# One-hots turned one item ahead of their combine, and a loop bound loaded inside the loop before

## Chip, cores and metric

One core of one Trainium2 chip runs the whole kernel. The metric is the device time in microseconds, the median over runs; beside it stands one profiled execution, from whose trace all rows come.

## What is computed

One layer of a streaming encoder: a token mixer (attention and a gated recurrence) and then a mixture of experts, for 256 tokens of width 1024. The change touches the second half alone, which the reference writes as follows (cut):

```python
top_logit, top_e = lax.top_k(logits, 4)            # 4 of 32 experts for each of 256 tokens
gate = jax.nn.softmax(top_logit, axis=-1)
...
def expert_block(args):                            # a block of tokens of one expert
    hu = t_pad[tok] @ w_up[e] + b_up[e]            # 1024 -> 2048
    x_glu = jnp.minimum(hu[:, 0::2], 7.0)
    x_lin = jnp.clip(hu[:, 1::2], -7.0, 7.0)
    act = x_glu * jax.nn.sigmoid(1.702 * x_glu) * (x_lin + 1.0)
    return act @ w_down[e] + b_down[e]             # 1024 -> 1024
...
y = jax.ops.segment_sum(rows * w_rows[:, None], row_token, num_segments=N + 1)[:N]
```

Everything is float32. The weights of the 32 experts are 12 MB each, and all of them are read.

## The kernel before

The five engines have an instruction stream each, written out by hand, and are tied together by semaphores. After the mixer (about the first 330 us) comes the expert loop. The tokens of an expert are cut into **items** of up to 32 tokens (`CAP`); this input has 53 items for 32 experts, so most experts have one item and some have two to five. The experts stand in an order `p` = 0 to 31; a table `tab` in SBUF holds the first item of each, and each engine reads it at run time, as the number of items is data.

**Weights.** SP loads each expert as 12 pieces of 1 MB, 8 of `w_up` and 4 of `w_down`, into a ring of 20 slots (line L440). Ahead of a load into a used slot it waits until the piece that lay there has served every item of its expert (`slot_used`). So SP runs at most some 20 MB ahead and then waits for TensorE.

**TensorE**, for each expert, runs two loops over its items. The up loop does, for item i: `up` (bias L1052, then 64 matmul records on 8 slots, L1059), `gather(i + 1)` (L1004: picks the next item's tokens by a one-hot), `turn_gathered(i + 1)` (L1012: two transposes, after ACT has copied the gathered tokens, L694), and `turn_act(i)` (L1067: two transposes, after DVE has finished the activation). After that loop `end_of(p + 1)` loads the next expert's end from `tab` into a register (L1092). For p = 0 `zero_y` (L1020) opens the accumulators of y in PSUM; for p = 1 `biases` (L1042) adds the down biases. The down loop does, for item i: `combine(i - 1)` (L1032: scatters the rows of the item before, weighted by its gates, into y; it needs `rows` and `ohgT`), `down(i)` (L1078, 64 matmul records on 4 slots; it needs `actT`), and `turn_hot(i)` (L1087: two transposes of the gated one-hot `ohg` into half of PSUM bank 5). One more `combine` follows the last expert.

**DVE**, for each expert: a first loop `activate(i)` (the compare for the gather, L1471; the activation; the copy of the turned tokens, L1494), a second loop `gated_hot(i)`: compare (L1471), multiply by the gates (L1500, gives `ohg`), wait for `turn_hot(i)`, copy the transposed one-hot from bank 5 to `ohgT` (L1505).

**ACT** copies the gathered tokens (L694), computes the sigmoid (L698), copies the turned activations to `actT` or keeps them (L712, L719), and in the second loop copies the rows of `down` from PSUM (`copy_rows`, L703) and then the kept activations of the next item to `actT` (L726). **POOL** picks one bias selector per expert (L515).

`ohgT_ready` is counted once by POOL's first fill of `ohgT` and then by each copy; `comb_done` counts the combines; `act_stored` counts the activations that have been copied.

Of the kernel before, what the change touches and what calls it, by code (L numbers as in the profile page):

```python
# [29 lines left out]
E = 32  # L30
# [29 lines left out]
def hybrid_block(nc, x, c, w_ada, b_ada, g_pre_mix, g_post_mix, w_in, b_in, w_conv, b_conv, w_rg_a, b_rg_a,  # L60
                 w_rg_x, b_rg_x, lru_lambda, attn_sinks, w_br_attn, w_br_lru, w_mix_out, g_pre_moe, g_post_moe,
                 w_router, b_router, w_up, b_up, w_down, b_down, out):
    with ExitStack() as ctx:
# [246 lines left out]
        act_stored = sem("act_stored")  # L310
# [5 lines left out]
        ohgT_ready = sem("ohgT_ready")  # L316
# [11 lines left out]
        comb_done = sem("comb_done")  # L328
# [415 lines left out]
        def _(pe):  # L744
# [254 lines left out]
            def gather(i):  # L999

                pe.wait_ge(oh_ready, i + 1)
                for h in range(TH):
                    for c in range(4):
                        ins = pe.matmul(gathered[32 * c:32 * c + 32, :], oh[:, h, :], u2[:, h, 256 * c:256 * c + 256],  # L1004
                                        start=(h == 0), stop=(h == TH - 1), tile_position=(0, 32 * c))
                ins.then_inc(gather_done, 1)

            def turn_gathered(i):

                pe.wait_ge(xg_copied, i + 1)  # L1010
                for b in range(2):
                    ins = pe.transpose(turned[:, P * b:P * b + P], xg_tok[:, P * b:P * b + P], ident[:, :])  # L1012
                ins.then_inc(xgT_done, 1)
# [69 lines left out]

            def turn_hot(i):
                pe.wait_ge(ohg_ready, i + 1)
                for h in range(TH):
                    ins = pe.transpose(hot_turned[:, P * h:P * h + P], ohg[:, h, :], ident[:, :])  # L1087
                ins.then_inc(ohgT_done, 1)

            def end_of(p):  # L1090

                return pe.value_load(tab[0:1, p + 1:p + 2], min_val=1, max_val=ITEMS - 1)  # L1092

            pe.wait_ge(tab_ready, 1)
            first, end = 0, end_of(0)
# [4 lines left out]
            for p in range(E):  # L1100
                with pe.Fori(first, end) as i:
                    up(i, p)
                    gather(i + 1)
                    turn_gathered(i + 1)
                    pe.wait_ge(ohgT_ready, first + 1)
                    turn_act(i)
                following = end_of(p + 1) if p < E - 1 else None
                if p == 0:
                    zero_y()
                if p == 1:  # L1110
                    biases()
                with pe.Fori(first, end) as i:
                    combine(i - 1).then_inc(comb_done, 1)
                    down(i, p)
                    pe.wait_ge(act_stored, end)
                    turn_hot(i)
                first, end = end, following
            combine(first - 1).then_inc(yacc_done, 1)
            for n, (at, kept, _) in enumerate(gate2_rows):
# [5 lines left out]
        def _(v):  # L1125
# [370 lines left out]
            def gated_hot(i):  # L1496

                same_slot(ohg_h, i).then_inc(ohg_half, 1)
                v.wait_ge(ohg_half, i + 1)
                v.tensor_tensor(ohg.rearrange("p h (r s) -> p h r s", r=4),  # L1500
                                ohg_h.rearrange("p h (o s) -> p h o s", o=1).to_broadcast([P, TH, 4, CAP]),
                                gate_item[:, :, bass.ds(i, 1)].rearrange("p h (o u) -> p h o u", o=1)
                                .to_broadcast([P, TH, 4, CAP]), ALU.mult).then_inc(ohg_ready, 1)
                v.wait_ge(ohgT_done, i + 1)
                v.tensor_copy(ohgT, bank[5][:, 256:512]).then_inc(ohgT_ready, 1)  # L1505

            with v.Fori(0, E) as p:
                first, end = items_at(v, p)
                with v.Fori(first, end) as i:
                    activate(i)  # L1510
                with v.Fori(first, end) as i:
                    gated_hot(i)

            v.wait_ge(gate2_done, 1)
            link(v.tensor_copy(gate2_b, gate2_ps[:, :, :].rearrange("p b n -> p (b n)")))
# [38 lines left out]
```

## Time and profile before

| | us |
|---|---|
| median of three runs | 1344.1 |
| lowest and highest of them | 1343.85, 1346.0 |
| the profiled execution, its own time | 1346.66 |
| its span, first to last instruction | 1343.4 |
| TensorE busy (matmuls) | 1135.1 (84% of the span) |
| VectorE busy | 378.1 (28%) |
| ScalarE busy | 256.7 (19%) |
| GpSimd busy | 48.5 (4%) |
| read from HBM | 465.76 MB |

The page gives each engine's busy time, then the span in 40 slices of some 33.6 us, with the share of time that the DMA engines were busy in tenths, and then the chain of work that ended last, by engine. Busy shares are means over very different stages here, so the trace is read by stretches: the table by windows first, then SP's issues, and then single hand-overs in the timeline. In the timeline a row is: start, length, engine, line, operation, what is written and read, shape, number of instructions, and in brackets the idle time of the engine before it with what ended that.

### The profile page before, as it was taken

How to read it: one execution, taken by the hardware profiler on the slowest of the kernel's cores; microseconds unless marked ns; L12 is line 12 of the kernel's file. 1: busy time of each engine (PE TensorE's matmuls, PEld its weight loads, DVE VectorE, ACT ScalarE, POOL GpSimd, SP SyncE). 2: the span in 40 equal slices, each digit the busy share in tenths (PEclk: the TensorE clock that was granted, in tenths of full speed). 3: DMA queues.
4: the chain of work that ended last, by engine and by line, in shares of the span. 5: the costliest groups of instructions: out<-in, count | busy, mean ns of one | idle time of the engine just before them, and what ended most of it. 6: DMA issues, size and time to landing. Idle time of an engine off the chain costs nothing.

```text
span 1343.4 us, 26930 instructions
## 1 busy us (share of the span) xinstructions
PE 1135.1 (84%) x10507; PEld 559.9 (42%) x10507; DVE 378.1 (28%) x880; ACT 256.7 (19%) x548; POOL 48.5 (4%) x114
## 2 busy tenths in 40 slices
PE   3999989997989786788988798988687897878986
PEld 1887768864443241232433234332131432324332
DVE  1467677645121121111111021211011211212213
ACT  1217754112111111011111011111011110101112
POOL 3000001040000000000000000000000000000000
PEclk9999999997898898798999799988797997979988
DMA  9975445644799999999899986899999999998996
GB/s 374 319 274 224 177 159 187 230 162 164 295 378 416 417 417 418 417 417 418 325 418 417 416 331 250 365 418 417 417 416 416 417 418 417 417 418 346 369 417 279
DMA packets 96049, 468.94 MB, mean 349 GB/s; under 512 B 8494, under 2 KB 9752, under 8 KB 60104
## 3 DMA queue, kind: packets, MB, share of 16 engines
q1 hardware_dynamic: 93584, 465.60, 86.0%
q10 hardware_dynamic: 2024, 1.72, 0.4%
q8 instruction: 56, 0.92, 0.3%
q0 software_dynamic: 368, 0.57, 0.2%
q14 instruction: 17, 0.14, 0.0%
HBM read 465.76 MB, written 2.10 MB: 348 GB/s over the span
## 4 chain that ended last, share of the span: by engine, by line
PE 42%; SPq 27%; DMA 19%; DVE 7%; issue 4%; ACT 1%; POOLq 0%; POOL 0%; DVEq 0%; ACTq 0%
SPq L440 26%; DMA store<-in_w_up_dram 15%; PE gate_ps L1059 12%; PE y_ps L813 9%; PE bank L1078 6%; PE y_ps L901 4%; PE y_ps L1032 2%; PE y_ps L933 2%; DMA store<-in_w_ada_dram 2%; DMA store<-in_w_down_dram 2%; PE bank L1004 1%; PE gate_ps L1052 1%; PE gate_ps L1067 1%; DVE mod_add L1489 1%; DVE mod_add L1492 1%
## 5 line engine op out<-in xcount | busy, mean ns | idle before, releaser
L1059 PE MATMUL gate_ps<-store,mod_add 128*32 128x512 f32 x3392 | 437.1, 653 | 77.9 <-DMA store<-in_w_up_dram 77.8
L1059 PEld LDWEIGHTS gate_ps<-store,mod_add 128*32 128x32 f32 x3392 | 110.5, 114 | 360.1 <-DMA store<-in_w_up_dram 178.3
L1078 PE MATMUL bank<-store,mod_add 128*32 128x256 f32 x3392 | 204.7, 393 | 6.2 <-DMA store<-in_w_down_dram 6.1
L813 PE MATMUL y_ps<-store 128*128 128x256 f32 x656 | 148.7, 384 | 2.5 <-PE y_ps L813 1.5
L1485 DVE TENSOR_SCALAR mod_add<-gate_ps 128x256 f32<-128x256 f32 x53 | 22.5, 424 | 451.3 <-PE gate_ps L1059 451.3
L1078 PEld LDWEIGHTS bank<-store,mod_add 128*32 128x32 f32 x3392 | 106.0, 113 | 98.5 <-issue 28.9
L813 PEld LDWEIGHTS y_ps<-store 128*128 128x128 f32 x656 | 123.9, 192 | 23.8 <-issue 7.5
L698 ACT ACTIVATE mod_add<-mod_add 128x256 f32<-128x256 f32 x53 | 22.1, 417 | 460.4 <-DVE mod_add L1485 460.4
L1505 DVE COPY kz<-gate_ps 128x256 f32<-128x256 f32 x53 | 22.5, 424 | 292.0 <-PE gate_ps L1087 292.0
L1032 PE MATMUL y_ps<-pT,kz 32*128 32x256 f32 x864 | 64.9, 414 | 37.4 <-issue 23.2
L703 ACT ACTIVATE pT<-bank 128x256 f32<-128x256 f32 x53 | 20.3, 383 | 289.9 <-PE bank L1078 289.9
L1004 PE MATMUL bank<-page_g,sc 128*32 128x256 f32 x864 | 65.0, 419 | 0.7 <-DVE sc L1471 0.7
L1032 PEld LDWEIGHTS y_ps<-pT,kz 32*128 32x128 f32 x864 | 43.2, 189 | 49.5 <-issue 31.4
L1004 PEld LDWEIGHTS bank<-page_g,sc 128*32 128x32 f32 x864 | 31.9, 121 | 49.5 <-issue 39.7
L698 ACT ACT_TABLE_LOAD x32 | 41.1, 1283 | 41.7 <-issue 41.7
L1012 PE MATMUL bank<-ident,pT 128*128 128x128 f32 x108 | 24.2, 306 | 26.7 <-ACT pT L694 26.7
L515 POOL CAST sc<-item_sel 96x32 bf16 (+1 forms) x32 | 6.6, 206 | 989.3 <-PE gate_ps L1059 961.0
L1471 DVE TENSOR_TENSOR sc<-kz,pos_item 128x64 f32<-128x64 f32 x107 | 24.1, 225 | 53.3 <-issue 53.3
L1012 PEld LDWEIGHTS bank<-ident,pT 128*128 128x128 f32 x108 | 11.1, 144 | 55.1 <-ACT pT L694 54.9
L901 PE MATMUL y_ps<-store 128*128 128x256 f32 x128 | 28.1, 380 | 1.0 <-ACT store L591 0.7
L901 PE MATMUL y_ps<-page_g,store 128*128 128x256 f32 x128 | 28.1, 380 | 0.3 <-PE y_ps L901 0.3
L933 PE MATMUL y_ps<-store 128*128 128x512 f32 x64 | 27.7, 594 | 0.0
(329 smaller groups left out, 851.0 us busy)
## 6 DMA issues: line engine op xcount, KB each, us to landing
store<-in_w_up_dram SPq DMA_DIRECT2D x256, 1024.0 KB, 20.4
store<-in_w_down_dram SPq DMA_DIRECT2D x128, 1024.0 KB, 23.2
store<-in_w_ada_dram SPq DMA_DIRECT2D x12, 2048.0 KB, 12.4
store<-in_w_in_dram SPq DMA_DIRECT2D x10, 2048.0 KB, 9.0
store<-in_w_br_attn_dram SPq DMA_DIRECT2D x2, 2048.0 KB, 7.9
store<-in_w_br_lru_dram SPq DMA_DIRECT2D x2, 2048.0 KB, 8.2
store<-in_w_mix_out_dram SPq DMA_DIRECT2D x2, 2048.0 KB, 8.6
store<-in_x_dram SPq DMA_DIRECT2D x1, 1024.0 KB, 5.4
```

What stands on the lines that cost most here:

```text
L440: sp.dma_start(dst, src).then_inc(w_slot[k], 16)
L698: a.activation(sig, glu, ACT.Sigmoid, scale=ALPHA).then_inc(sig_ready, 1)
L813: ins = pe.matmul(proj[t % 2], w[:, k, :], uT[:, k, :], start=(k == 0), stop=(k == KT - 1))
L901: ins = pe.matmul(proj[q % 2], w[:, k, :], src[:, k, :], start=(k == 0), stop=(k == KT - 1))
L933: ins = pe.matmul(bank[2 * h + cc][:, :], glT[:, k, P * h:P * h + P], w[:, k, :], start=(k == 0), stop=(k == KT - 1))
L1004: ins = pe.matmul(gathered[32 * c:32 * c + 32, :], oh[:, h, :], u2[:, h, 256 * c:256 * c + 256], start=(h == 0), stop=(h == TH - 1), tile_ ...
L1012: ins = pe.transpose(turned[:, P * b:P * b + P], xg_tok[:, P * b:P * b + P], ident[:, :])
L1032: ins = pe.matmul(y_ps[:, r, 256 * h:256 * h + 256], ohgT[part, P * h:P * h + P], rows[part, :], start=False, stop=False, skip_group_check ...
L1059: ins = pe.matmul(hu[32 * c:32 * c + 32, :], xgT[:, k % 2, k // 2, :], ring[:, at, 512 * c:512 * c + 512], start=False, stop=(k == KT - 1) ...
L1078: ins = pe.matmul(dn[32 * r:32 * r + 32, 0:256], actT[:, P * b + 32 * q:P * b + 32 * q + 32], ring[:, at, D * b + 256 * r:D * b + 256 * r ...
L1471: return v.tensor_tensor(dst, iota_s[:, :, :], pos_item[:, :, bass.ds(i, 1)].to_broadcast([P, TH, CAP]), ALU.is_equal)
L1485: v.tensor_scalar(glu, bank[4][:, 0:512:2], LIMIT, None, ALU.min).then_inc(glu_ready, 1)
```

## The change

The one-hot's life is moved one item ahead. `gated_hot` no longer copies; a new `turned_hot(i, end)` does, after waits for the expert's activations (`act_stored`), for the transposes, and for `combine(i - 1)` (which frees `ohgT`). DVE builds the one-hot of item 0 ahead of all loops, and in its second loop copies that of item i and builds that of item i + 1. TensorE turns the one-hot of item 0 behind `zero_y`, and that of item i + 1 after `down(i)`, with a new wait until bank 5 has been copied out. The second edit moves the load of the next expert's end into the up loop, between `gather` and `turn_gathered`, so that it is done once for each item in place of once for each expert.

```diff
             def turn_hot(i):
                 pe.wait_ge(ohg_ready, i + 1)
+                pe.wait_ge(ohgT_ready, i + 1)
                 for h in range(TH):
                     ins = pe.transpose(hot_turned[:, P * h:P * h + P], ohg[:, h, :], ident[:, :])
                 ins.then_inc(ohgT_done, 1)
...
                     up(i, p)
                     gather(i + 1)
+                    if p < E - 1:
+                        following = end_of(p + 1)
                     turn_gathered(i + 1)
                     pe.wait_ge(ohgT_ready, first + 1)
                     turn_act(i)
-                following = end_of(p + 1) if p < E - 1 else None
                 if p == 0:
                     zero_y()
+                    pe.wait_ge(act_stored, end)
+                    turn_hot(0)
                 if p == 1:
                     biases()
                 with pe.Fori(first, end) as i:
                     combine(i - 1).then_inc(comb_done, 1)
                     down(i, p)
                     pe.wait_ge(act_stored, end)
-                    turn_hot(i)
+                    turn_hot(i + 1)
...
                                 .to_broadcast([P, TH, 4, CAP]), ALU.mult).then_inc(ohg_ready, 1)
+
+            def turned_hot(i, end):
+
+                v.wait_ge(act_stored, end)
                 v.wait_ge(ohgT_done, i + 1)
+                v.wait_ge(comb_done, i + 1)
                 v.tensor_copy(ohgT, bank[5][:, 256:512]).then_inc(ohgT_ready, 1)
 
+            gated_hot(0)
             with v.Fori(0, E) as p:
                 first, end = items_at(v, p)
                 with v.Fori(first, end) as i:
                     activate(i)
                 with v.Fori(first, end) as i:
-                    gated_hot(i)
+                    turned_hot(i, end)
+                    gated_hot(i + 1)
```

## Rows read from the trace of the kernel before

**Rows 1.** The page: DMA busy in 40 slices, and the chain by engine.
```profile
DMA  9975445644799999999899986899999999998996
...
PE 42%; SPq 27%; DMA 19%; DVE 7%; issue 4%; ACT 1%; POOLq 0%; POOL 0%; DVEq 0%; ACTq 0%
```

**Rows 2.** Table by stretches: start and end, length, engines' busy time, clock, DMA, GB/s.
```profile
355.00:365.50 10.50, 9.80 (x99) 5.70 (x95) 2.23 (x6) 1.17 (x3) 0.00 (x0) 1.00 0.11 18
...
385.00:388.50 3.50, 3.50 (x68) 2.14 (x65) 0.28 (x1) 0.00 (x0) 0.00 (x0) 1.00 0.36 73
388.50:612.90 224.40, 178.96 (x1801) 65.37 (x1792) 33.22 (x92) 29.06 (x60) 1.66 (x8) 0.88 1.02 416
...
661.00:667.50 6.50, 5.89 (x102) 3.46 (x98) 1.03 (x3) 0.80 (x2) 0.00 (x0) 1.00 0.09 39
...
798.50:807.50 9.00, 8.30 (x84) 3.23 (x80) 2.22 (x6) 1.17 (x3) 0.00 (x0) 1.00 0.12 33
...
828.00:843.00 15.00, 13.49 (x224) 8.01 (x227) 2.81 (x9) 1.88 (x5) 0.00 (x0) 1.00 0.01 2
...
1239.00:1247.00 8.00, 7.39 (x134) 4.25 (x122) 1.03 (x3) 0.80 (x2) 0.00 (x0) 1.00 0.13 26
```

**Rows 3.** Timeline of SP's queue: the first load that ends a standstill.
```profile
387.04 1.20 SPq L440 DMA_DIRECT2D store<-in_w_up_dram  x2
...
806.24 0.38 SPq L440 DMA_DIRECT2D store<-in_w_down_dram  x1
...
842.07 1.20 SPq L440 DMA_DIRECT2D store<-in_w_up_dram  x2
...
1244.95 1.20 SPq L440 DMA_DIRECT2D store<-in_w_up_dram  x2
```

**Rows 4.** Last transposes to combine, twice (timeline), and the load's own record (line L1092).
```profile
814.01 0.41 PE L1067 MATMUL gate_ps<-ident,mod_add 128*128 128x128 f32 x2 [0.15 <-DVE mod_add L1492]
...
815.23 1.75 PE L1032 MATMUL y_ps<-pT,kz 32*128 32x256 f32 x16 [0.82 <-issue]
...
1324.41 0.41 PE L1067 MATMUL gate_ps<-ident,mod_add 128*128 128x128 f32 x2 [0.15 <-DVE mod_add L1492]
...
1324.95 1.15 PE L1032 MATMUL y_ps<-pT,kz 32*128 32x256 f32 x16
...
L1092 PEldq TENSOR_LOAD <-cols x32: 297/302/490, 333.6 to 1303.5; - x32
```

**Rows 5.** Timeline between two items of one expert, and the next item's transposes.
```profile
827.38 0.38 ACT L703 ACTIVATE pT<-bank 128x256 f32<-128x256 f32 x1 [4.91 <-PE bank L1078]
827.72 0.42 DVE L1505 COPY kz<-gate_ps 128x256 f32<-128x256 f32 x1 [4.55 <-PE gate_ps L1087]
...
828.29 1.15 PE L1032 MATMUL y_ps<-pT,kz 32*128 32x256 f32 x16 [0.61 <-DVE kz L1505]
828.45 0.43 DVE L1500 TENSOR_TENSOR sc<-sc,gate_item 128x256 f32<-128x256 f32 x1
...
829.37 3.66 PE L1078 MATMUL bank<-store,mod_add 128*32 128x256 f32 x64
832.96 0.44 PE L1087 MATMUL gate_ps<-ident,sc 128*128 128x128 f32 x2
```

**Rows 6.** Timeline behind a gather: ACT's copy and the transposes that wait for it.
```profile
812.98 0.38 ACT L694 ACTIVATE pT<-bank 128x256 f32<-128x256 f32 x1
813.41 0.20 PEld L1012 LDWEIGHTS bank<-ident,pT 128*128 128x128 f32 x2 [0.97 <-ACT pT L694]
```

**Rows 7.** Timeline of ACT around the last combine.
```profile
1330.79 1.28 ACT L730 ACT_TABLE_LOAD   x1
...
1332.08 0.20 ACT L730 ACTIVATE c_sig<-eps 128x1 f32<-128x1 f32 x1
...
1332.50 1.02 ACT L733 ACTIVATE page_g<-y_ps 128x1024 f32<-128x1024 f32 x1 [0.21 <-PE y_ps L1032]
```

**Rows 8.** Table by stretches: the one stretch at half clock within an expert.
```profile
815.64:819.06 3.42, 3.42 (x39) 1.62 (x34) 0.00 (x0) 0.00 (x0) 0.00 (x0) 0.50 1.06 430
```

## The prediction

> **What bounds the kernel now.** I read the page first: its DMA line by slices and its chain by engine [rows 1]. From slice 10 on, where the expert loop starts (about 336 us), the DMA engines are nearly full, with dips; the chain names TensorE first and the DMA queue second. So two things bound the loop in turn, and the next view must say when. That is the table by stretches [rows 2]. The reader is to see that between 388.5 and 612.9 us the transfers run at 416 GB/s, which is all they give anywhere, and that there are stretches in which they stand almost still: 355 to 365.5, 385 to 388.5, 661 to 667.5, 798.5 to 807.5, 828 to 843 and 1239 to 1247 us, with 2 to 73 GB/s. (A seventh, near 1217 us, is under 2 us.) TensorE is busy for nine tenths of each or more. The weight ring is full there; SP may load again only when TensorE has finished with a slot. Every expert's weights must pass, so the loop lasts as long as its transfers at full rate plus these standstills. **An edit on TensorE is worth what it takes off a standstill, and nothing elsewhere.**
>
> Which TensorE work ends a standstill is read from the queue's issues [rows 3]. At 387.04, 842.07 and 1244.95 us, and alike near 666, the first load issued is one of w_up, into a slot that the last item's `down` of an expert of several items has just given back. The other kind ends in a load of w_down, as at 806.24, released by the last item's `up`. In the timeline the four experts ahead of the first kind have 3, 4, 5 and 4 items, 16 in all. Ahead of each of the last three TensorE had waited for weights, so its lead starts anew there, and what is saved inside the expert comes off its standstill in full as long as it is shorter than the standstill (3.5 to 15 us).
>
> **Part 1: the gate one-hot is turned and copied an item ahead.** Between two items of an expert the order now is: last matmul of `down`, two transposes of the one-hot, DVE's copy of them into `ohgT`, then `combine` [rows 5]. ACT's copy of the rows starts at 827.38 and takes 0.38, so ends at 827.76; DVE's copy starts at 827.72 only, as it needs the transposes, and ends at 828.14; `combine` starts at 828.29, after 0.61 us idle that are put down to that copy. With the change `ohgT` is filled while `down` runs, and the row copy is the later of the two. ACT to TensorE hands over in 0.05 us: the copy of the gathered tokens ends at 812.98 + 0.38 = 813.36 and the next weight load begins at 813.41 [rows 6]; a matmul follows its weight load by 0.03 or so. So `combine` would start at about 827.85: 0.44 us saved. If the hand-over is as long as DVE's of today (828.14 to 828.29, 0.15), it is 827.91 and 0.38. I take 0.42, bounds 0.38 and 0.44.
>
> What is late next? `down` needs `actT`, which ACT copies right behind the row copy (it is the next thing on its queue); it now has 1.08 us of `combine` ahead of it (828.29 to 829.37), and the ACT copy of 0.42 us ends near 828.3, half a microsecond before the earlier `down` would need it. The transposes are now those of the next item and stand in the same place, 0.44 us that end at 827.7, before the rows are there. So neither is late.
>
> The added waits. DVE waits for `combine` of the item before (comb_done) ahead of its copy; queued behind are the building of the next one-hot and the next expert's compare for the gather. From the start of the copy to the end of the build DVE takes 828.45 + 0.43 - 827.72 = 1.16 us [rows 5]. In the new order that begins when `combine` ends, about 829.4, and ends near 830.6; the transposes that need it come at 832.96. 2.3 us of `down` cover it. DVE gets to the next expert earlier than now. The new wait of TensorE on `ohgT_ready` is met by the same margin. Before the loop DVE builds one more one-hot, 0.22 + 0.43 us, while TensorE is in a first `up` of some 7 us. Cost of all this: nothing, and if the cover were gone, at most the 0.42 that was gained.
>
> On the four paths there are 2 + 3 + 4 + 3 = 12 such hand-overs: 12 x 0.42 = 5.0 us (4.6 to 5.3).
>
> **Part 2: the end of the next expert is loaded in the up loop.** Now TensorE's sequencer does it between the last transposes of the activations and the first `combine`. Where it is done, the transposes start at 814.01 and `combine` at 815.23, 1.22 us later, 0.82 of it idle for "issue"; for the last expert, which loads no end, they start at 1324.41 and 1324.95, 0.54 apart [rows 4]. So the load costs 1.22 - 0.54 = 0.68 us on this path, though its own record has a median of 302 ns only: register operations and an assertion follow. `combine` needs nothing that is late there, so it would start 0.68 earlier. Three of the four paths have this place once (the experts of 4, 5 and 4 items): 2.0 us.
>
> The first expert has no such plain gain: there `zero_y` stands first, and the change sets `turn_hot(0)` behind it, two transposes of 0.44 us. 0.68 - 0.44, less a hand-over of up to 0.15: 0.1 to 0.25, I take 0.2.
>
> In the loop the load is repeated for each item, between the gather and the transposes of the gathered tokens. There TensorE waits anyway: its weight loads stand idle for 0.97 us until ACT's copy has arrived [rows 6]. 0.68 fit under 0.97, so I cost the repeats at nothing. If the load could start only when the gather has drained, it would have 0.5 us instead, and turn out 0.1 late per item: 16 items, 1.6 us. If nothing hid it, 16 x 0.68 = 10.9 us. A gain is excluded, as the place has no such load today.
>
> The Trainium skill, "DMA: Bandwidth & Descriptors", section "Latency and other measured facts", gives a floor of about 600 ns for a tensor_load. It speaks against putting one into a loop, and in this trace it fits the gap of 0.68 better than the record of 302 ns. With 16 exposed loads of 0.6 us the sum would come out near 2 us slower than before (an estimate); with the cover of the gather it changes nothing.
>
> **The end.** The last `combine` also waits for DVE's copy now, but ACT is loading a table meanwhile (1330.79 + 1.28) and runs a small copy until 1332.28; the squares that need `combine` start at 1332.50 after 0.21 idle [rows 7]. So only 0.2 of the 0.42 come off.
>
> **The sum:** 5.0 + 2.0 + 0.2 + 0.2 = 7.4 us. The profiled execution has a span of 1343.4 and a time of 1346.7; the median of the runs is 1344.1, its neighbours 1343.85 and 1346.0. Taken off the span it gives 1336.0, off the median **1336.7 us**. A change under 0.2%, 2.7 us, can't be told from none here.
>
> **The rivals.**
> (a) The load in the loop is exposed. Its place is between gather and transposes, its price 0.68 for each of 16 items; all of it gives 1344.1 - 7.4 + 10.9 = 1347.6, slower. It decides from 7.4 / 16 = 0.46 us exposed per item. For it: the page's rule above, and that a sequencer is in order, so what follows waits. Against: the 0.97 of idle time behind the gather.
> (b) The waits go but the time stays, about 1343.5: the standstills are refilled by something else, for instance if the load is ended by SP's own pace, or a new wait on `ohgT_ready` takes the place of the old. Against: the four issues follow the slot's release, the standstills have 2 GB/s at the lowest, and DVE has 2.3 us in hand.
> (c) TensorE's clock. It is granted 0.5 (1.2 GHz) from 815.64 to 819.06 [rows 8], right behind the hole of 0.82 us that part 2 shortens, amid an expert that otherwise runs at 1.0. There `combine` takes 1.75 us against 1.15 [rows 4, 5], and TensorE is busy in all of the 3.42 us, so half of them, 1.7, are lost, ahead of the longest standstill. If the shorter hole keeps the clock up, 1336.7 - 1.7 = 1335.0. The other experts have the same hole without such a drop, so another may fall there: 1338.4. The Trainium skill, "TensorE: Matmul & The Clock Gate", section "What's actually happening", has it that half rate is the default and activity lifts it; by that the sign is a gain, and the trace shows one such drop in four experts, so it gets a small chance.
>
> **How the numbers follow.** Forecast 0.69; (c) with a gain 0.09, with a loss 0.04; (b) 0.11; (a) 0.07. Faster by over 0.2% (under 1341.4): 0.82; within: 0.11; slower: 0.07. Range: low end with every term at its best (5.3 + 2.0 + 0.25 + 0.2 = 7.8), the clock's 1.7 and 1 us of spread: 1333.6, so 1333.5. High end with the hand-overs at 0.38, 1.6 us lost in the loop and the clock's 1.7 the other way: 7.4 - 0.4 - 1.6 - 1.7 = 3.7, 1340.4, and 0.6 of spread: 1341. That leaves (a) and (b) out, 0.18.
>
> **What the profile of after would show.** Part 1: items inside an expert 5.3 us apart in place of 5.71, the idle time ahead of `combine` put down to ACT's row copy, some 0.2 us, DVE's copy inside `down`. Part 2: 0.54 from transposes to `combine` in every expert; 53 register loads in place of 32 (one ahead of the loop and one an item but in the last expert, whose single item loads none); an unchanged distance from gather to transposes. Standstills ending in w_up loads shorter by 1 to 2.4 us, the others unchanged, and transfers between them at the same rate. Wrong it would be if the gather's transposes move back, if the transposes of the one-hot wait for DVE, or if the standstills keep their length.

## The result, and the profile after

| | before | after |
|---|---|---|
| median of four runs | 1343.97 us | 1332.72 us |
| lowest and highest | 1341.89, 1346.0 | 1332.03, 1333.23 |
| ratio of the times | | 0.9914, 95% interval 0.9899 to 0.9929 |
| profiled execution: time, span | 1346.66, 1343.4 | 1332.03, 1330.2 |

11.3 us came off where 7.4 had been forecast. The sign and the places are as the prediction has them; the time lies just below the low end of its range, 1333.5. (Of the runs reported below, one of part 2 alone took 3761.54 us and one of the repeated kernel before 2773.08, far from all others; the medians and ratios leave them out.)

The page's line of DMA slices and its chain, after:

```profile
DMA  9976545554699999999899996999999999999996
...
PE 41%; SPq 30%; DMA 17%; DVE 6%; issue 3%; ACT 2%; POOLq 0%; POOL 0%; DVEq 0%; ACTq 0%
```

Beside [rows 1] TensorE has lost a point of the chain, the transfers have lost two and the DMA queue has won three: the queue's pace and the transfers have 47% of it together, 46% before. The table by stretches says where, and beside it SP's issues that end the standstills (start, length, engine, line, operation, what is written and read, count):

```profile
355.00:364.50 9.50, 8.80 (x88) 4.17 (x84) 2.23 (x6) 1.17 (x3) 0.00 (x0) 1.00 0.16 42
...
387.00:608.00 221.00, 176.89 (x1773) 62.76 (x1776) 32.33 (x90) 28.81 (x60) 1.65 (x8) 0.88 1.02 417
660.00:664.00 4.00, 4.00 (x79) 2.23 (x72) 1.21 (x4) 0.00 (x0) 0.00 (x0) 1.00 0.24 55
...
823.00:836.00 13.00, 12.73 (x210) 7.05 (x204) 2.19 (x7) 1.98 (x5) 0.00 (x0) 1.00 0.18 49
```

```profile
384.30 2.92 SPq L440 DMA_DIRECT2D store<-in_w_up_dram  x4
...
661.87 2.92 SPq L440 DMA_DIRECT2D store<-in_w_up_dram  x4
...
801.23 2.95 SPq L440 DMA_DIRECT2D store<-in_w_down_dram  x4
...
832.88 2.92 SPq L440 DMA_DIRECT2D store<-in_w_up_dram  x4
...
1232.22 2.92 SPq L440 DMA_DIRECT2D store<-in_w_up_dram  x4
```

The second of them was this row before:

```profile
666.46 2.92 SPq L440 DMA_DIRECT2D store<-in_w_up_dram  x4
```

Transfers between the standstills run at 417 GB/s, as they did at 416 [rows 2]. So nothing was won in the bandwidth; what was won is the lead of the issues over those of before [rows 3]: 387.04 - 384.30 = 2.7 us, then 4.6, 5.0, 9.2 and 12.7. The lead grows where one of the four experts was passed, by 2.7, 1.9, 4.2 and 3.5 us where the prediction has 1 to 2.4, and hardly ahead of the load of w_down (0.4). The end of the span is 13.2 earlier.

How a hand-over between two items looks now, in the expert of five items (timeline, as [rows 5]):

```profile
819.48 0.44 PE L1088 MATMUL gate_ps<-ident,sc 128*128 128x128 f32 x2
819.62 0.38 ACT L703 ACTIVATE pT<-bank 128x256 f32<-128x256 f32 x1 [4.45 <-PE bank L1078]
820.05 0.74 PEld L1032 LDWEIGHTS y_ps<-pT,kz 32*128 32x128 f32 x16 [0.37 <-ACT pT L703]
820.05 1.15 PE L1032 MATMUL y_ps<-pT,kz 32*128 32x256 f32 x16
...
821.34 0.42 DVE L1514 COPY kz<-gate_ps 128x256 f32<-128x256 f32 x1 [4.13 <-PE y_ps L1032]
...
822.01 0.42 DVE L1504 TENSOR_TENSOR sc<-sc,gate_item 128x256 f32<-128x256 f32 x1
...
824.72 0.44 PE L1088 MATMUL gate_ps<-ident,sc 128*128 128x128 f32 x2
...
825.29 0.93 PE L1032 MATMUL y_ps<-pT,kz 32*128 32x256 f32 x12
```

`combine` starts at 820.05, 0.05 us after the row copy ends (819.62 + 0.38); before, it started 0.53 after it. It now waits for ACT, not for DVE. The next `combine` stands 825.29 - 820.05 = 5.24 us on, where before it was 5.71. DVE's copy runs right behind `combine`, the one-hot is built at 822.43, and its transposes come at 824.72: 2.3 us in hand, as worked out.

The place between the two loops, in the expert of five items and then in the first one, after; the last fence is the first one before:

```profile
809.00 0.41 PE L1067 MATMUL gate_ps<-ident,mod_add 128*128 128x128 f32 x2
...
809.57 1.15 PE L1032 MATMUL y_ps<-pT,kz 32*128 32x256 f32 x16 [0.17 <-issue]
```

```profile
369.67 0.41 PE L1067 MATMUL gate_ps<-ident,mod_add 128*128 128x128 f32 x2 [0.15 <-DVE mod_add L1496]
...
370.03 1.02 PE L1020 MATMUL y_ps<-pT 1*128 1x512 bf16 x4
...
371.11 0.44 PE L1088 MATMUL gate_ps<-ident,sc 128*128 128x128 f32 x2
371.47 0.74 PEld L1032 LDWEIGHTS y_ps<-pT,kz 32*128 32x128 f32 x16 [0.17 <-issue]
```

```profile
370.88 0.41 PE L1067 MATMUL gate_ps<-ident,mod_add 128*128 128x128 f32 x2 [0.15 <-DVE mod_add L1492]
371.90 1.02 PE L1020 MATMUL y_ps<-pT 1*128 1x512 bf16 x4 [0.61 <-issue]
373.27 1.15 PE L1032 MATMUL y_ps<-pT,kz 32*128 32x256 f32 x16 [0.35 <-PE y_ps L1020]
```

In the expert of five, 0.57 us lie between the starts of the transposes and of `combine`, 1.22 before [rows 4]: 0.65 saved. In the first expert it was 373.27 - 370.88 = 2.39 and is 1.80: 0.59 saved, although two transposes were added.

And the load in the up loop, with the copy behind the gather (timeline), and the load's line (operation, count, shortest, median and longest ns):

```profile
807.97 0.38 ACT L694 ACTIVATE pT<-bank 128x256 f32<-128x256 f32 x1
808.40 0.20 PEld L1012 LDWEIGHTS bank<-ident,pT 128*128 128x128 f32 x2 [0.97 <-ACT pT L694]
```

```profile
L1093 PEldq TENSOR_LOAD <-cols x53: 296/303/487, 334.0 to 1285.8; - x53
```

53 loads instead of 32, and the transposes still wait 0.97 us for ACT, as in [rows 6]: the load costs nothing there.

### The profile page after: what moved, and what is told of

Its sections match the earlier page's. It is cut to its first block, busy times and chain, and to the rows that moved or that the text cites. A ratio compares the mean times of both kernels' runs of the same rounds, so it can differ in the third digit from the quotient of the medians.

```text
span 1330.2 us, 27213 instructions
## 1 busy us (share of the span) xinstructions
PE 1129.1 (85%) x10509; PEld 550.1 (41%) x10509; DVE 377.1 (28%) x882; ACT 256.6 (19%) x548; POOL 48.5 (4%) x114
## 4 chain that ended last, share of the span: by engine, by line
PE 41%; SPq 30%; DMA 17%; DVE 6%; issue 3%; ACT 2%; POOLq 0%; POOL 0%; DVEq 0%; ACTq 0%
SPq L440 29%; DMA store<-in_w_up_dram 13%; PE gate_ps L1059 12%; PE y_ps L813 9%; PE bank L1078 6%; PE y_ps L901 4%; PE y_ps L933 2%; PE y_ps L1032 2%; DMA store<-in_w_ada_dram 2%; DMA store<-in_w_down_dram 2%; PE bank L1004 1%; PE gate_ps L1067 1%; PE gate_ps L1052 1%; DVE mod_add L1493 1%; DVE mod_add L1496 1%
## 5 line engine op out<-in xcount | busy, mean ns | idle before, releaser
L1059 PEld LDWEIGHTS gate_ps<-store,mod_add 128*32 128x32 f32 x3392 | 105.6, 113 | 373.3 <-DMA store<-in_w_up_dram 190.8
L1078 PE MATMUL bank<-store,mod_add 128*32 128x256 f32 x3392 | 199.3, 383 | 22.6 <-DMA store<-in_w_down_dram 22.6
L1078 PEld LDWEIGHTS bank<-store,mod_add 128*32 128x32 f32 x3392 | 102.8, 110 | 111.1 <-DMA store<-in_w_down_dram 32.5
## 6 DMA issues: line engine op xcount, KB each, us to landing
store<-in_w_ada_dram SPq DMA_DIRECT2D x12, 2048.0 KB, 12.4
```

The lines of the kernel that those rows point to most:

```text
L1059: ins = pe.matmul(hu[32 * c:32 * c + 32, :], xgT[:, k % 2, k // 2, :], ring[:, at, 512 * c:512 * c + 512], start=False, stop=(k == KT - 1) ...
L1078: ins = pe.matmul(dn[32 * r:32 * r + 32, 0:256], actT[:, P * b + 32 * q:P * b + 32 * q + 32], ring[:, at, D * b + 256 * r:D * b + 256 * r ...
```

## The experiments

Times are medians in us; a ratio is to the kernel before, run on the same chip, with its 95% interval.

**The two halves.** Part 1 alone takes over the one-hots and leaves the load between the loops; part 2 alone moves the load only:

```
part 2 alone                                  part 1 alone, on TensorE (DVE as in the change)
   gather(i + 1)                                 turn_hot: + pe.wait_ge(ohgT_ready, i + 1)
+  if p < E - 1:                                 p == 0:   + turn_hot(0)  behind zero_y
+      following = end_of(p + 1)                 down loop: turn_hot(i)  ->  turn_hot(i + 1)
   turn_gathered(i + 1)
...
-  following = end_of(p + 1) if p < E - 1 else None
```

> The one-hot an item ahead, the load of the next end left behind the up loop. By the count of hand-overs: 12 inside the four experts whose standstills end in a w_up load, at the 0.47 us that the changed kernel's trace shows, 5.6, and 0.2 at the end: 1344.0 - 5.8 = 1338.2. The first expert gains nothing, since the transposes added behind zero_y stay and the load does too. Theory clock-by-part-1: the 2.8 us that the count leaves open (11.3 measured, 8.5 counted) come with this part: 1335.4. If the standstills were not what sets the end, 22 hand-overs would count, 10.3 us: 1333.7.

Measured: 1335.74, ratio 0.9936 (0.9921 to 0.9952), so about 8 us.

> The load of the next end in the up loop alone, the one-hot as before. By the count: 4 experts x 0.65 = 2.6 us: 1341.4. Theory clock-by-part-2: the stretch at half clock in the five-item expert (1.6 us) is a result of the hole that the load makes, so it goes too: 1339.8, and no half clock between the last up and the second down of that expert. If the load in the loop were exposed: slower than 1344.

Measured: 1339.74, ratio 0.9973 (0.9961 to 0.9985), so about 4 us.

> The changed kernel again, for its time beside the two halves and a second trace. 1332.7. If the open 2.8 us are chance of the clock, its half-clock stretches stand elsewhere than in the first trace of it, and the sum of the two halves' gains falls short of the whole by up to 2.8.

Measured: 1333.02, ratio 0.9915 (0.9897 to 0.9934).

> The kernel before again, for a second trace: 1344.0. Theory clock-by-hole: the half clock at the five-item expert's first combine is there again, and the first up of the first expert again takes about 9.5 us. Theory chance: one or both are gone or moved.

Measured: 1345.1, ratio 1.0007 (0.9993 to 1.0021).

The halves add up: 8 + 4 is a little more than the whole change's 11.3. Both medians exceed the count (5.8 and 2.6 us by the traces), by some 2 and 1.4 us. The intervals are wide beside that: 6.5 to 10.6 us for part 1, which leaves the count out, and 2.0 to 5.2 for part 2, which holds it. Each expectation had the whole surplus come with its half, and each median fits that, which cannot be so of both; to which half the surplus belongs is not shown.

What the surplus may be is seen in the profile of the kernel before in this set (timeline of TensorE at the first expert's boundary, and the table by stretches at three of the four experts ahead of a standstill):

```profile
371.77 1.15 PE L1032 MATMUL y_ps<-pT,kz 32*128 32x256 f32 x16 [0.35 <-PE y_ps L1020]
372.85 5.29 PE L1078 MATMUL bank<-store,mod_add 128*32 128x256 f32 x64
```

```profile
372.80:376.20 3.40, 3.40 (x36) 1.55 (x36) 0.00 (x0) 0.00 (x0) 0.00 (x0) 0.50 1.04 423
816.50:819.90 3.40, 3.40 (x36) 1.38 (x32) 0.00 (x0) 0.00 (x0) 0.00 (x0) 0.50 1.06 428
1226.10:1229.50 3.40, 3.40 (x36) 1.58 (x36) 0.00 (x0) 0.00 (x0) 0.00 (x0) 0.50 1.06 423
```

`down` takes 5.29 us in place of 3.66, at the granted clock 0.50 (1.2 GHz): 1.63 us more, and that in three of the four boundaries here, where the profile that the prediction had showed it in one [rows 8]. So how often it comes differs from one execution to the next.

**Which experts matter.** The load is moved only for the four experts ahead of a standstill, and then only for the others:

```
     gather(i + 1)
-    if p < E - 1:
+    if p in (0, 9, 14, 27) and p < E - 1:        # or: p not in
         following = end_of(p + 1)
...
+    if not (p in (0, 9, 14, 27)):                # behind the loop
+        following = end_of(p + 1) if p < E - 1 else None
```

> The changed kernel with the load in the up loop only for the experts p = 0, 9, 14 and 27, those whose standstills end in a w_up load; the other 27 load the end behind the up loop as before. Theory standstills: what TensorE loses elsewhere costs nothing, so 1333.0 like the whole change. Rival, every expert counts: 27 x 0.65 = 17 us slower, or some of it.

Measured: 1332.66, ratio 0.9909 (0.989 to 0.9928): all of the whole change's gain.

> The opposite: the load in the up loop for all experts but p = 0, 9, 14 and 27. Theory standstills: like the one-hot alone, 1335.7. Rival, every expert counts: near the whole change, 1333.

Measured: 1336.56, ratio 0.9945 (0.9927 to 0.9963): as part 1 alone. The other 27 loads, which wait for weights anyhow, gain and cost nothing that shows, where the first run's rival asked up to 17 us. That bears out the first claim of the prediction, that an edit counts only ahead of a standstill.

**Is the load in the loop covered?** Three loads instead of one, and the load behind `turn_act`, where nothing covers it:

```
three loads                                exposed
     if p < E - 1:                             gather(i + 1)
+        end_of(p + 1)                      -  if p < E - 1:
+        end_of(p + 1)                      -      following = end_of(p + 1)
         following = end_of(p + 1)             ...
                                               turn_act(i)
                                            +  if p < E - 1:
                                            +      following = end_of(p + 1)
```

> The changed kernel with the load done three times in a row in the loop (two of them unused). It measures the cover. If TensorE's sequencer could start on them only when the gather is drained (0.5 us of cover): 16 items x 1.5 = 24 us, 1357. If they start when the last weights of the gather are issued (0.97 of cover): 16 x 1.0 = 16, 1349. If the sequencer is far enough ahead to do all three while up and gather still run: 1333.

Measured: 1331.51, ratio 0.9903 (0.9885 to 0.9922). With three loads: the line of the load, over the whole run and then from 799 to 812 us alone, and the transposes behind the gather in that stretch:

```profile
L1093 PEldq TENSOR_LOAD <-cols x157: 293/301/491, 334.4 to 1290.0; - x157
...
L1093 PEldq TENSOR_LOAD <-cols x3: 296/301/302, 806.5 to 807.8; - x3
```

```profile
808.88 0.20 PEld L1012 LDWEIGHTS bank<-ident,pT 128*128 128x128 f32 x2 [0.97 <-ACT pT L694]
```

Three loads, some 2 us of sequencer time at the 0.65 that one costs where it is exposed, and still the same 0.97 behind the gather. So the cover is not the 0.97 of idle time that the prediction named: 2 us don't fit into it. The sequencer is ahead of the array here: the three loads start from 806.5 to 807.8 us, the first while the matmuls of `up` still run (the gather's begin at 807.32), the last about 1.1 us ahead of the transposes at 808.88. With the one load of the changed kernel it starts at 806.0, where the gather's matmuls begin at 806.84 and the transposes at 808.40.

> The whole change, but the load of the next expert's end stands behind turn_act in the up loop instead of ahead of turn_gathered, so nothing covers it. Theory (in-loop loads are free only because TensorE's sequencer reaches them while it is ahead of the array): each of the 16 items of the four experts on the path (3, 4, 5 and 4) pays about 0.65 us, the price that the before's boundary showed, 16 x 0.65 = 10.4 us over the whole change's 1332.9, so about 1343.3; if the new standstills of about 0.8 us also make the clock fall in front of some of the next up steps, more, up to about 1350. Rival (the load is cheap wherever it stands, and the change's gain came from the one-hots alone): 1333 to 1334.

Measured: 1345.16, ratio 1.0012 (0.9998 to 1.0025), so by the medians 12.4 us above the whole change, by the ratios 13, where the count has 10.4 and rival (a) 10.9. TensorE from the transposes to the next `up` (timeline):

```profile
349.87 0.41 PE L1067 MATMUL gate_ps<-ident,mod_add 128*128 128x128 f32 x2 [0.15 <-DVE mod_add L1496]
351.08 0.40 PE L1052 MATMUL gate_ps<-mod_mul,sc 96*32 96x512 bf16 x4 [0.80 <-issue]
```

0.80 us idle, put down to "issue" as in [rows 4]; the first expert's boundary also had a half-clock step in this profile. So rival (a) had its price nearly right; it was the place of the load, between gather and transposes, that ruled it out. The Trainium skill, "DMA: Bandwidth & Descriptors", section "Latency and other measured facts", gives some 600 ns for a tensor_load: where it is exposed the runs agree (0.65), and where the sequencer is ahead it shows nowhere.

**The clock at the boundary.** Four transposes of the identity into the hidden rows' bank, which is idle there, fill a part of the standstill ahead of the load, in the kernel before, in part 1 alone; or they stand behind the load:

```
+    for _ in range(4):
+        pe.transpose(hu[:, 0:P], ident[:, :], ident[:, :])
     following = end_of(p + 1) if p < E - 1 else None      # or: the two lines behind this one
```

> The kernel before, with four more transposes of the identity into PSUM bank 4, which is free there, between the up loop and the load of the next end: work that nobody reads, some 0.8 us, which the array does while the sequencer loads. Combine starts no earlier than before. Theory clock-by-hole: the half-clock stretches at the change from up to down in the experts of 3, 4, 5 and 4 items (one of four in the first trace of before, three of four in the second) go, and the time falls by some 1 to 3 us although work was added: 1341 to 1343. Rival, the clock has nothing to do with the hole: 1344, or slower.

Measured: 1342.45, ratio 0.9986 (0.9974 to 0.9998): 2.0 us less, though work was added, with an interval that ends just short of no change. The expert of five items (timeline of TensorE):

```profile
814.77 0.41 PE L1067 MATMUL gate_ps<-ident,mod_add 128*128 128x128 f32 x2
815.05 0.65 PE L1108 MATMUL gate_ps<-ident 128*128 128x128 f32 x4
816.02 1.15 PE L1032 MATMUL y_ps<-pT,kz 32*128 32x256 f32 x16 [0.32 <-issue]
```

`combine` comes 1.25 us behind the transposes, as late as without the fillers, but only 0.32 of it are idle, and it runs at its full 1.15.

> The kernel before, with the same four transposes of the identity at the boundary, but behind the load instead of ahead of it: the same work is added, but the standstill in front of it stays as long as it was. Theory (the length of the standstill decides): half-clock steps at boundaries come as in the kernel before, the transposes lie on the path at up to 0.4 us in each of four boundaries, 1344.0 to 1346. Rival (more work at the boundary is what keeps the clock up, wherever it stands): no half-clock steps, and the 1342.5 that the transposes ahead of the load gave.

Measured: 1343.68, ratio 1.0 (0.9988 to 1.0012). The transposes cost their 0.3 in each boundary (1.51 us from the transposes to `combine` instead of 1.21), 1.2 in all, and the median is 0.3 above that of the kernel before. The interval reaches 1.6 us to either side, so it tells neither whether the 1.2 were paid in full nor whether some of it was given back. The first expert's step had its half-clock stretch, as the theory has it; the other three had none. Theory and rival both stand.

> The one-hots ahead only, the load still between the loops, with four transposes of the identity into the idle hidden-row bank between the up loop and the load, which cut the standstill of the array at the boundary. Theory (a part of what the moved load gave is the clock, which falls to half after that standstill in some executions of some boundaries): no combine and down at a boundary runs at half clock, and the time falls from the 1335.7 of the one-hots alone to between 1333.0 and 1334.5, though the load is still exposed. Rival (only the path counts): no change, 1335.7, or up to 0.3 us more at each of four boundaries, 1336.9.

Measured: 1336.03, ratio 0.9942 (0.9925 to 0.996). A miss: no half-clock step in the profile, and no gain over the 1335.74 of part 1 alone.

Then the standstill was doubled with a second load, with and without transposes ahead of each load, in both kernels:

```
+    for _ in range(4):                                     # not in the two unfilled kernels
+        pe.transpose(hu[:, 0:P], ident[:, :], ident[:, :])
+    following = end_of(p + 1) if p < E - 1 else None
+    for _ in range(4):                                     # not in the two unfilled kernels
+        pe.transpose(hu[:, 0:P], ident[:, :], ident[:, :])
     following = end_of(p + 1) if p < E - 1 else None
```

> The kernel before with two loads of the next expert's end between the loops instead of one, so that the array stands about 1.5 us at each boundary instead of 0.8. Both theories price the path at four boundaries x 0.65 = 2.6 us over the before's 1343.9. Theory (a longer standstill makes the half clock likelier there): besides that, more of the four boundaries take a combine and down at half clock, each 1.64 us; with all four of them instead of the 1.5 that the profiles so far show, 4 us more, 1347.5 to 1351. Rival (the half clock there is chance, and the standstill has no hand in it): 1346.5.

Measured: 1347.47, ratio 1.0021 (1.001 to 1.0033): 2.5 us above the kernel before on the same chip (1345.01), which is the price of the path alone. The theory asked for up to 4 more, and the profile has one half-clock step in four boundaries.

> The kernel before with two loads between the loops, and four transposes of the identity into the idle hidden-row bank ahead of each of them. The second four lie on the path at 0.3 us a boundary, as the transposes behind the load did. Theory (standstill sets the clock): no half-clock step at a boundary, so 1343.9 + 2.6 + 1.2 less the 2.5 of the drops, about 1345.2, and at least 2.5 us below the two loads without transposes. Rival: 1343.9 + 2.6 + 1.2 = 1347.7, 1.2 us above them.

Measured: 1345.61, ratio 1.0005 (0.9996 to 1.0014): 1.9 us less than with two loads alone, with more work, where the theory asked for 2.5. The first expert's step in the profile has its half clock here too.

> The one-hots ahead only, with two loads between the loops instead of one. Path: four boundaries x 0.65 = 2.6 us over the one-hots alone (1335.9), so 1338.5 by the rival that the clock has no part in it. Theory (standstill sets the clock): up to four boundaries with a half-clock step, 1339.5 to 1343.

Measured: 1338.6, ratio 0.9958 (0.9945 to 0.997), as the rival has it.

> The one-hots ahead only, with two loads between the loops and four transposes ahead of each. Path: 2.6 us for the second load and 1.2 us for the second four transposes, over the 1335.9 of the one-hots alone with or without transposes, which showed no gain from them. Theory (standstill sets the clock): no half-clock step at a boundary, about 1338.5 to 1339.7, at least 1 us below the two loads without transposes. Rival: 1339.7, 1.2 us above them.

Measured: 1338.87, ratio 0.9955 (0.9942 to 0.9968): no less, so the theory missed.

(The 1.2 us that these expectations set for the second four transposes were wrong: they stand ahead of a load, and the profiles show 1.83 and 1.90 us from the transposes to `combine` without and with them.) Counted over all profiles, the first `combine` and `down` behind a boundary ran partly at half clock (step 7.35 instead of 5.71, or 6.88 instead of 5.24, each 1.64 more) so often:

| load and filler at the boundary | profiles | first expert | experts of 4, 5 and 4 items |
|---|---|---|---|
| load exposed, one or two, no filler | 7 | 6 of 7 | 4 of 21 |
| load with filler, one set of it behind a load | 3 | 2 of 3 | 0 of 9 |
| load with filler ahead of it only | 2 | 0 of 2 | 0 of 6 |
| no load there | 8 | 0 of 8 | 0 of 24 |

So the half clock belongs to boundaries where the load stands: 10 of 28 without filler, none of 32 without load. A longer standstill did not make it likelier (two loads: 2 of 8). For the kernel before, the first row gives 6/7 x 1.64 + 3 x 4/21 x 1.64 = 2.3 us a run, an estimate from few profiles. Two differences of times are of that size: in the kernel before, transposes ahead of the load took 2.0 us off, and with two loads 1.9. With the one-hots ahead they took nothing off, twice, and I have no reason for that.

**A version that beats both?** The kernel after also runs routing and a part of its first `up` at half clock. Transposes of the identity into an empty bank were put where TensorE waits for VectorE there:

```
     ins.then_inc(lg_done, 1)
+    for _ in range(12):                     # fuller: 12
+        pe.transpose(bank[5][:, 0:P], ident[:, :], ident[:, :])
...
+    ... range(8)                            # fuller: 28, ahead of pe.wait_ge(blocks_ready, 2)
+    ... range(4)                            # fuller: 8, ahead of pe.wait_ge(posm_ready, 2)
+    ... range(4)                            # fuller: 8, ahead of the first gather
```

> The whole change, with 28 transposes of the identity into a bank that stands empty, put where TensorE waits for VectorE during routing: 12 behind the router's logits, 8 ahead of the block sums, 4 ahead of the positions' transposes, 4 ahead of the first gather. In the kernel after, the granted clock is half from about 318 to 342 us, and the first up step takes 8.2 us instead of 7.0. Theory (the array's own standstills in routing keep the clock down): the first gather, its transposes and the first up step run at full clock, 1.1 to 2.5 us are saved, about 1331. Rival 1 (the clock doesn't rise for such short fillers, and they hide in waits): 1333. Rival 2 (the fillers at half clock overrun the waits): 1333.5 to 1335.

Measured: 1331.11, ratio 0.9909 (0.9892 to 0.9926). The table by stretches:

```profile
328.40:331.90 3.50, 2.00 (x19) 1.70 (x19) 2.85 (x17) 0.00 (x0) 0.00 (x0) 0.99 0.00 0
331.90:335.00 3.10, 2.91 (x13) 2.18 (x12) 1.81 (x10) 0.74 (x2) 0.20 (x1) 0.50 0.17 21
335.00:338.70 3.70, 3.70 (x25) 2.04 (x24) 0.52 (x2) 0.38 (x1) 0.00 (x0) 0.50 0.89 361
338.70:342.00 3.30, 3.04 (x28) 1.09 (x31) 1.65 (x5) 1.28 (x1) 0.00 (x0) 1.00 1.00 415
```

The clock rose behind the first fillers, fell again behind 1.5 us in which TensorE had nothing, and was up for the first `up`, which took 7.07 us; the first gather still ran at half clock. The time is what the theory asked, but beside the whole change's 0.9914 and 0.9915 the ratio shows no gain.

> The whole change with more transposes of the identity in routing than the 28 before: 12 behind the router's logits, 28 ahead of the block sums, 8 ahead of the positions' transposes, 8 ahead of the first gather. With the 28, the granted clock rose at 328.4 us, and fell again at 331.9, right behind 1.5 us in which the array stood; the first up ran at full clock, 7.07 us. Theory (a standstill of 1.5 us ends the full clock, the added 20 close it): full clock from about 328 us on, the first gather takes 1.0 us instead of 1.9, and the first up starts earlier than at 339.9; about 1 us below the 28 and 2 us below the whole change, 1330. Rival (the added work overruns the waits, 20 more at 0.07 to 0.2 us): 1332 to 1335.

Measured: 1331.43, ratio 0.9917 (0.9904 to 0.9931). The same stretches, and the first `up` (timeline):

```profile
328.40:331.90 3.50, 3.50 (x18) 3.50 (x18) 2.68 (x16) 0.00 (x0) 0.00 (x0) 0.50 0.00 0
331.90:335.00 3.10, 3.10 (x30) 2.87 (x29) 0.69 (x5) 0.00 (x0) 0.00 (x0) 0.97 0.02 5
335.00:338.70 3.70, 3.30 (x35) 2.17 (x33) 1.65 (x7) 0.73 (x2) 0.20 (x1) 1.00 0.39 111
```

```profile
340.30 7.07 PE L1065 MATMUL gate_ps<-store,mod_add 128*32 128x512 f32 x64 [0.26 <-DVE mod_add L1490]
```

> The whole change as it is, on the chip of the fuller routing, so that the two are compared on one chip: 1332.7, and the first up at half clock for a part of its 8 to 9.5 us.

Measured: 1332.14, ratio 0.9922 (0.9908 to 0.9935). With the fuller fillers the clock came up later, near 332 us, so that the 28 transposes ahead of the block sums ran long at half clock and overran the wait they were to fill: `up` starts at 340.30, not earlier than the 339.9 of the sparser fillers. Once up, the clock stayed. Their time is 0.7 us below the kernel after on the same chip, with spreads that overlap (1330.31 to 1333.32 against 1331.42 to 1333.53): no more than a hint of a gain.

## Why the prediction was right in its places and low in its size

**What bounds the kernel: right.** The transfers kept their rate, the standstills got shorter, and moving the load for the 27 other experts changed nothing that shows.

**Part 1: mechanism right, its term too small.** The hand-over gave 5.71 - 5.24 = 0.47, not 0.42 and above the bound of 0.44. The step that failed is "a matmul follows its weight load by 0.03 or so": here it starts with it, at 820.05. 12 x 0.47 = 5.6 instead of 5.0. The added waits cost nothing, as worked out.

**Part 2: right for the three experts** (0.65 each against 0.68, 2.0 in all), **wrong for the first.** "0.68 - 0.44, less a hand-over of up to 0.15" counted the new transposes in full. But `combine` had also waited 0.35 behind `zero_y`, and the transposes stand in that time; 0.59 came off, not 0.2. The load in the loop is free, as forecast, but not for the reason given: it is the sequencer's lead that hides it, and three loads fit. (The loss of "0.1 late per item" in the range should by its own figures be 0.68 - 0.5 = 0.18, so 2.9 us in place of 1.6 and a high end near 1342.3; nothing of it came.)

**The end:** the 0.21 of idle time ahead of the squares [rows 7] is gone, as forecast.

By the trace of after, the sum is thus 5.6 + 2.0 + 0.6 + 0.2 = 8.4 us, 1.0 over the forecast. The measured 11.3 (9.5 to 13.6 by the interval of the ratio) hold 2.9 more:

- *Outside the span.* The kernel after needs 1.83 to 1.87 us beyond its span; the 76 runs of the kernel before in the first three sets and of its copy need 1.79 to 3.50, 2.33 in the mean. That is 0.5 us. None of the 6 runs of part 1 alone is over 1.9; but the 12 runs of the kernel before with two loads, which has no part 1, need only 1.80 to 1.96 as well. So what sets it is not shown, and it lies outside the profile.
- *The clock.* This is the step that the prediction got most wrong. "The trace shows one such drop in four experts, so it gets a small chance", 0.09 for a gain: it read one execution as the rate of the place, and set the drop against the forecast as a rival, while it is a loss to be expected at each boundary and belongs in the sum. In the first two profiles of the kernel before the boundaries cost 1 and 3 of such drops, in those without a load there none. By the Trainium skill, "TensorE: Matmul & The Clock Gate", section "What's actually happening", activity lifts the clock from its half rate; the two runs of the kernel before with transposes ahead of the load agree (2.0 and 1.9 us off), the two of part 1 alone do not.
- *What stays open.* That the half clock at these boundaries came only where the load stands is shown (10 of 28, none of 32). That it is worth 2.3 us is an estimate, which fillers bear out in the kernel before (2.0 and 1.9) and not in part 1 alone (-0.3 and -0.3). Nor do the halves divide as it would have them: part 1 alone gained 8.1, 1.8 more than the count and the 0.5 outside the span, though the load still stands at its boundaries and its profile has such a drop; moving the load on top of it gained 2.7 (1335.74 to 1333.02) or, for the four experts alone, 3.9 (1336.56 to 1332.66), where the count has 2.6 and the drops would add some 2. With intervals of some 2 us to either side the runs can't tell. The length of the standstill as the cause is not shown either, since two loads brought no more drops.

In the pair of profiles the lead of the issues can be followed step by step. From 801.23 to 832.88 it grew by 4.2, and the expert of five between them gives 4 x 0.47 + 0.65 + 1.64 of the drop of [rows 8] = 4.2. From there to 1232.22 it grew by 3.5, where the expert of four gives 3 x 0.47 + 0.65 = 2.1 and had no drop. The rest is mostly in its first item, the last piece of `up`, which had waited for its weights, and the gather behind it, before and after (timeline of TensorE):

```profile
1190.27 1.93 PE L1059 MATMUL gate_ps<-store,mod_add 128*32 128x512 f32 x8 [0.58 <-DMA store<-in_w_up_dram]
...
1191.98 1.93 PE L1004 MATMUL bank<-page_g,sc 128*32 128x256 f32 x16
```

```profile
1180.81 1.57 PE L1059 MATMUL gate_ps<-store,mod_add 128*32 128x512 f32 x8 [0.65 <-DMA store<-in_w_up_dram]
...
1182.20 1.04 PE L1004 MATMUL bank<-page_g,sc 128*32 128x256 f32 x16
```

Before, the granted clock was 0.50 from 1190.27 to 1193.90; after, it was 1.00 in the gather. That is 0.36 + 0.89 = 1.25 us, and profiles with and without the change have either, so it is chance and no part of the gain.

**The rivals.** (a) fell: the load in the loop costs nothing where it stands, and 12.4 us where it is laid bare. (b) fell: no new wait took the old one's place. (c) came in, beside the forecast and not instead of it: the drop is in the profiles with the load at the boundary and in none without, and its share of the time stays an estimate.

One more reading of a single execution was at work: the first `up` took 9.55 us in the profile of before and 8.17 in that of after, by half clock at the start of the loop. Profiles of both kernels have either, so of the 13.2 us between the two spans 1.4 are chance too, less the 0.4 by which `up` began later. The two rows, before and after (timeline of TensorE):

```profile
339.55 9.55 PE L1059 MATMUL gate_ps<-store,mod_add 128*32 128x512 f32 x64
```

```profile
339.93 8.17 PE L1059 MATMUL gate_ps<-store,mod_add 128*32 128x512 f32 x64
```

The later ones take 7.07, as in the fuller routing above.

## What to carry to other kernels

When the weights stream at full rate, find the stretches in which the transfers stand still and count only edits that shorten the work ahead of the issue that ends one; the same edit elsewhere is worth nothing. A register load costs two thirds of a microsecond where the array waits for the sequencer and nothing where the sequencer is ahead, so put it behind long matmul work. When one profile shows a half-clock stretch behind a short standstill, treat it as a loss that any like place may have in some executions, and put an estimate of it into the sum of a change that removes the standstill; take more than one profile before you set its rate.

## What was not expected of the hardware

Dummy transposes made a tuned kernel a little faster: 2.0 us off (0.3 to 3.5) with four of them at each boundary, which add 0.65 us of work to a place where `combine` starts no earlier than without them. A second and third register load in a row, some 1.3 us more of the sequencer's time in each item, did not show in the time at all (1331.51 against 1332.7 and 1333.0). And TensorE's clock in routing was at 0.99 for 3.5 us, back at 0.50 behind a stand of 1.5 us, and at 1.00 for the first `up`, all within 14 us.
